# Neighbourhood attention: half copy ahead of the second exponential, projection tiles spread over a pair, first tiles in front, last pair's output written in place

## The chip, the cores and the metric

One core of a Trainium2 chip runs the whole kernel in one launch. The time is that of the device in microseconds, measured over several executions; one further execution is recorded by the profiler. TensorE (PE, its weight loads PEld) multiplies, VectorE (DVE), ScalarE (ACT) and GpSimd (POOL) work on tiles, SyncE (SP) issues the transfers.

## What is computed

A trunk of two layers over 1024 latent tokens (a grid of 16 rows by 64 columns) and 256 context tokens, 1024 channels, float32. Layer 0 mixes tokens with a short convolution, layer 1 with a neighbourhood attention of 16 heads; each layer has a SwiGLU feed-forward part behind it. The change is in layer 1's attention:

```python
qkv = hl @ w_qkv
s_win = einsum('bhqd,bhrqcd->bhqrc', q_r, k_win) * scale + bias   # 8 rows x 16 columns round the query
s_ctx = einsum('bhqd,bkhd->bhqk', q_r, k_ctx) * scale             # all 256 context tokens
p = softmax(concatenate([s_win, s_ctx]), axis=-1)
o = einsum(p_win, v_win) + einsum(p_ctx, v_ctx)
yl = o @ w_o
```

## The kernel before

Every matrix product is made of three matmuls (high by high, low by high, high by low), so each operand is kept as a rounded high part and a low rest.

The attention stage goes over 8 pairs of heads (`i`). A pair has 8 units (`u`): four groups of 256 queries for each of the two heads; units 0 to 3 are head 0, units 4 to 7 head 1. The two blocks of 128 queries in a unit are `ab` 0 and 1. Pair 0 and the last two stand written out, pairs 1 to 5 are a loop.

For a unit TensorE makes the scores (L1498); VectorE adds the bias and mask and takes the maximum (`bias_scores`, L2652); ScalarE makes the exponential and its sum (`exponentials`, L2014); VectorE inverts the sum and GpSimd normalises (L2924). TensorE then transposes the probabilities in three groups (`turn`, L1512; groups are counted 0 to 23 over a pair), ScalarE and VectorE copy each group out as `pt_hi` (L2020) and `pt_lo` (L2663), and TensorE multiplies with the values (`values`, L1527). The result lies in two column halves of PSUM: ScalarE copies one (`half`, o_half, L2026), VectorE adds the other (`head_sum`, o_sum, L2673), ScalarE rounds the sum (`out_high`, o_st_hi, L2033), GpSimd takes the rest (`out_low`, o_st_lo, L2934), and SyncE stores both in `o_dram` (`store_o`, L837). They are loaded back a pair at a time (`load_o`, L843) for the output projection (L1094).

TensorE's free time in a pair is filled with the next pair's projections: five tiles of 24 matmuls (0: 256 context keys; 1 and 3: the first and last 512 keys; 2 and 4: the first and last 512 queries). `QK_CHUNKS` says at which groups how many matmuls of which tile run (`fill`, L1468), always in PSUM bank 7, and `QK_DRAINED` at which group ScalarE (`qk_high`, L1998) and VectorE (`qk_low`) take a finished tile out to `stage_hi` and `stage_lo`. SyncE stores the stage (`store_qk`, L788) and loads the parts back: head 0 first, late keys, late queries, then head 1 (`load_head1`, L802 and L796). There is one stage, so that

```python
at_least(act, qk_out, 32 * (NQK * i + n))   # qk_high: the tile before has been stored
```

stands in front of each drain. Tile 0 is made two pairs ahead, tiles 1 to 4 one pair ahead. `PANEL_AT` says behind which units ScalarE and GpSimd split the next weight panel (`split_hi`, w_hi, L1655).

The order on each engine is that in which its code is written: an instruction that waits holds up all behind it on its engine, and SyncE's loads wait likewise.

Of the kernel before, what the change touches and what calls it, by code (L numbers as in the profile page):

```python
# [15 lines left out]
ALU = mybir.AluOpType  # L16
# [27 lines left out]
def trunk(nc, x_t, ctx_t, c_t, mod_panels, mod_rest, mod_bias, norm_gains, conv_panels, conv_taps, ffn_panels,  # L44
# [21 lines left out]
    with ExitStack() as ctx:  # L66
# [268 lines left out]
        o_most_in, o_last_in = sem("o_most_in"), sem("o_last_in")  # L335
# [132 lines left out]

        def value_bank(i, u):
# [112 lines left out]
        def _(sp):  # L582
# [285 lines left out]
            store_qk(0, Q_LAST)  # L868
            load_late_queries0(0)
# [3 lines left out]
            def attention(i, panels=True, heads=True):  # L873

                first = isinstance(i, int) and i == 0
                if panels:
                    load_qk_panel(i + 2, 0)
                    load_qk_panel(i + 2, 1)
                elif heads:
                    for s in range(2):  # L880
                        load_panel("wo", s, 0, wo_panels[s])
                load_v(i, 1)
                if not first:
                    store_o(i - 1, UNITS - 1)
                if not heads:
                    load_o(2)
                if heads:
                    load_bias(i + 1, 0)
                store_o(i, 0)
                if heads:  # L890
                    store_qk(i + 1, 1)
                else:
                    load_o(3)
                store_o(i, 1)
                if heads:
                    store_qk(i + 1, 2)
                    load_head0(i + 1)
                else:
                    load_o(4)
                store_o(i, 2)  # L900
                if not heads:
                    load_o(5)
                store_o(i, 3)
                if heads:
                    store_qk(i + 1, K_LAST)
                    load_v(i + 1, 0)
                    load_bias(i + 1, 1)
                    load_late_keys0(i + 1)
                else:
                    load_o(6)  # L910
                store_o(i, 4)
                if heads:
                    store_qk(i + 1, Q_LAST)
                    load_late_queries0(i + 1)
                store_o(i, 5)
                if heads:
                    load_head1(i + 1)
                if heads and not panels:
                    load_o(0)
                if not heads:  # L920
                    sp.wait_ge(s_ready, 2 * UNITS * PAIRS)
                    for s in (2, 3):
                        load_panel("wo", s, 0, wo_panels[s])
                store_o(i, 6)
                if panels:
                    store_qk(i + 2, 0)
                elif heads:
                    load_o(1)
# [11 lines left out]
            store_o(PAIRS - 1, UNITS - 1)  # L940
            for side in o_out:
                sp.wait_ge(side, 16 * UNITS * PAIRS)
            for dst, dram in zip((o_hi, o_lo), o_dram):
                sp.dma_start(dst[:, PAIRS - 1].bitcast(F32), dram[PAIRS - 1]).then_inc(o_last_in, 16)
# [37 lines left out]
        def _(pe):  # L982
# [490 lines left out]
            for n in range(K_LAST):  # L1473
                if FIRST_BANKS[n] == V_REST_BANK:
                    pe.wait_ge(rest_ready, 2 * MORE_GROUPS + V_LAST)
                qk_matmuls(0, n, FIRST_BANKS[n], 0, QK_MATMULS)
            v_tile(V_LATE)
            v_tile(V_LATE + 1)
            qk_matmuls(0, K_LAST, FIRST_BANKS[K_LAST], 0, QK_MATMULS)
# [81 lines left out]
            pe.wait_ge(v_lo_done, len(V_ORDER) + 4)  # L1561
            pe.wait_ge(qk_lo_done, K_LAST)
            for ab in range(2):
                scores(0, 0, ab)
            qk_matmuls(0, Q_LAST, FIRST_BANKS[Q_LAST], 0, QK_MATMULS)
            scores(0, 1, 0)
            qk_matmuls(1, 0, QK_BANK, 0, QK_MATMULS)
            pe.wait_ge(attn_consts, 5)
            pe.wait_ge(qk_lo_done, K_LAST + 1)
            turn(0, 0, 0)  # L1570
            turn(0, 0, 1)
            scores(0, 1, 1)
            pe.wait_ge(qk_lo_done, NQK)
# [16 lines left out]
            def last_pair(kb):  # L1590
                if kb == PAIRS - 2:
                    pe.wait_ge(o_last_in, 32)
# [52 lines left out]
        def _(act):  # L1645
# [355 lines left out]
            for n in range(K_LAST):  # L2001
                qk_high(0, n, FIRST_BANKS[n])
            v_high(V_LATE)
            v_high(V_LATE + 1)
            qk_high(0, K_LAST, FIRST_BANKS[K_LAST])
            split_hi("qk", 1, 1)
# [21 lines left out]
            def out_high(i, u):  # L2028

                h0 = DH * (u % 2)  # L2030
                act.wait_ge(sum_done, UNITS * i + u + 1)
                at_least(act, o_out[u % 2], 16 * UNITS * i + 32 * (u // 2))
                act.activation(o_st_hi[h0:h0 + DH, :].bitcast(F32R), o_sum[h0:h0 + DH, :],  # L2033
                               ACT.Copy).then_inc(o_hi_done, 1)
# [31 lines left out]
            act.activation(warm[:], eps_col[:], ACT.Exp)  # L2066
# [3 lines left out]
            qk_high(0, Q_LAST, FIRST_BANKS[Q_LAST])  # L2070
            split_hi("qk", 0, 1)
# [43 lines left out]
        def _(dve):  # L2115
# [516 lines left out]
            for table in tables:  # L2632
                for first in (ZERO0, ZERO1):
                    dve.memset(table[:, first:first + TC], 0.0).then_inc(attn_consts, 1)
            v_low(V_LATE)
            v_low(V_LATE + 1)
            qk_low(0, K_LAST, FIRST_BANKS[K_LAST])
# [28 lines left out]
            def head_sum(i, u):  # L2666

                n = UNITS * i + u
                h0 = DH * (u % 2)
                dve.wait_ge(half_done, n + 1)  # L2670
                at_least(dve, o_hi_done, n - 1)
                at_least(dve, o_lo_done, n - 1)
                dve.tensor_tensor(o_sum[h0:h0 + DH, :], psum[0:DH, value_bank(i, u), 0:2 * P], o_half[0:DH, :],  # L2673
                                  ALU.add).then_inc(sum_done, 1)

            def attention(i, reach):
# [9 lines left out]
                for u in range(UNITS):  # L2686
# [22 lines left out]
            qk_low(0, Q_LAST, FIRST_BANKS[Q_LAST])  # L2709
            bias_scores(0, 1, 0)  # L2710
            qk_low(1, 0)
            bias_scores(0, 1, 1)
# [39 lines left out]
        def _(pool):  # L2752
# [174 lines left out]
            def out_low(i, u, started):  # L2927


                h0 = DH * (u % 2)  # L2930
                if h0:
                    pool.wait_ge(probs_done, started)
                pool.wait_ge(o_hi_done, UNITS * i + u + 1)
                pool.tensor_tensor(o_st_lo[h0:h0 + DH, :].bitcast(F32R), o_sum[h0:h0 + DH, :],  # L2934
                                   o_st_hi[h0:h0 + DH, :], ALU.subtract).then_inc(o_lo_done, 1)
                if h0:
# [23 lines left out]
            split_lo("qk", 1, 1)  # L2960
            normalise(0, 0, 0)
            normalise(0, 0, 1)
            split_lo("qk", 0, 1)
# [7 lines left out]
            for side in o_out:  # L2971
                pool.wait_ge(side, 16 * UNITS * PAIRS)
# [65 lines left out]
```

## Time and profile before

| | us |
|---|---|
| median of 3 runs (lowest, highest) | 2870.51 (2864.2, 2871.42) |
| the profiled execution | 2871.17 |
| its span, first to last instruction | 2869.4 |

In that span PE is busy 2758.6 us (96%), DVE 1933.0 (67%), POOL 1094.4 (38%), ACT 952.4 (33%); the mean granted clock of TensorE is 0.988 of full speed. The chain of work that ended last lies on PE for 82% of the span. The attention stage runs from about 1570 us (the last projections ahead of it) to 2057 us (the start of the output projection).

### The profile page before, as it was taken

Reading aid. Unit: us, or ns where it says so; the run is one execution under the profiler, and the core shown is the slowest. Engines: PE = TensorE matmul, PEld = TensorE weight load, DVE = VectorE, ACT = ScalarE, POOL = GpSimd, SP = SyncE. Lnnn points to the kernel's source line nnn. Section 1 sums busy time; section 2 is a strip of 40 time slices with the busy share of each in tenths; the row PEclk is TensorE's granted clock in tenths of the full one; section 3 lists DMA queues with packets and bytes.
Section 4 is the critical chain, followed back from the end, with each engine's and each line's share of the span. In section 5 each row is a group of like instructions: output and inputs, shape, how many; then the busy total and the mean of one; then the engine's idle time right before and its main releaser. Section 6 shows DMA issues by size and latency. Waiting matters only on the chain.

```text
span 2869.4 us, 42078 instructions
## 1 busy us (share of the span) xinstructions
PE 2758.6 (96%) x14290; PEld 2287.9 (80%) x14290; DVE 1933.0 (67%) x2826; ACT 952.4 (33%) x1678; POOL 1094.4 (38%) x792
## 2 busy tenths in 40 slices
PE   6999999899999999999999999999899999999998
PEld 3888888677788888889988788888777778888885
DVE  4777675777777777764765356556547877777777
ACT  4211111522222222234641366666413222222223
POOL 1212111124756556510001345455312575656552
PEclk9999999999999999999999999999999999999999
DMA  6322221031111111168567556556830111111111
GB/s 246 119 67 68 85 69 30 21 132 52 45 58 51 50 52 51 51 227 277 171 200 195 164 182 189 163 179 180 281 102 26 48 52 51 51 55 47 51 58 66
DMA packets 192341, 305.98 MB, mean 107 GB/s; under 512 B 61424, under 2 KB 125936, under 8 KB 192240
## 3 DMA queue, kind: packets, MB, share of 16 engines
q1 hardware_dynamic: 192240, 304.64, 32.8%
q8 instruction: 63, 1.03, 0.1%
q14 instruction: 38, 0.31, 0.0%
HBM read 255.28 MB, written 52.82 MB: 107 GB/s over the span
## 4 chain that ended last, share of the span: by engine, by line
PE 82%; DVE 4%; issue 3%; SPq 3%; ACT 3%; DMA 2%; POOL 2%; ACTq 0%; DVEq 0%; POOLq 0%
PE psum L1283 22%; PE psum L1135 19%; PE psum L1094 16%; PE psum L1468 6%; PE psum L1333 4%; PE psum L1421 3%; PE psum L1344 2%; PE psum L1527 2%; PE psum L1121 2%; PE psum L1498 2%; PE psum L1512 1%; ACT probs L2014 1%; SPq L662 1%; DVE residual L2239 1%; SPq L602 1%
## 5 line engine op out<-in xcount | busy, mean ns | idle before, releaser
L2239 DVE SCALAR_TENSOR_TENSOR residual<-psum,modulation,residual 128x512 f32<-128x512 f32 x896 | 639.5, 729 | 387.1 <-PE psum L1135 383.7
L2780 POOL TENSOR_TENSOR w_lo<-raw,w_hi 128x1024 fp32r<-128x1024 f32 x118 | 297.1, 2526 | 919.1 <-ACT w_hi L1655 914.4
L1135 PE MATMUL psum<-prod_hi,w_hi 128*128 128x512 f32 x896 | 350.2, 391 | 15.2 <-DVE residual L2239 10.5
L1135 PE MATMUL psum<-prod_lo,w_hi 128*128 128x512 f32 x896 | 343.5, 383 | 0.0
L1135 PE MATMUL psum<-prod_hi,w_lo 128*128 128x512 f32 x896 | 343.3, 383 | 0.0
L2813 POOL TENSOR_TENSOR w_lo<-raw,w_hi 128x512 fp32r<-128x512 f32 x175 | 259.4, 1482 | 209.6 <-ACT w_hi L1818 209.6
L1655 ACT ACTIVATE w_hi<-raw 128x1024 fp32r<-128x1024 f32 x186 | 194.0, 1057 | 429.4 <-PE psum L1094 173.2
L1283 PE MATMUL psum<-act_hi,w_hi 128*128 128x512 f32 x700 | 273.5, 391 | 6.1 <-POOL w_lo L2813 5.9
L1283 PE MATMUL psum<-act_hi,w_lo 128*128 128x512 f32 x700 | 272.6, 389 | 0.0
L1283 PE MATMUL psum<-act_lo,w_hi 128*128 128x512 f32 x700 | 272.5, 389 | 0.0
L1135 PEld LDWEIGHTS psum<-prod_hi,w_hi 128*128 128x128 f32 x896 | 168.3, 188 | 74.6 <-DVE residual L2239 33.9
L1818 ACT ACTIVATE w_hi<-raw 128x512 fp32r<-128x512 f32 x175 | 109.4, 626 | 344.8 <-PE psum L1283 343.7
L1094 PE MATMUL psum<-act_hi,w_hi 128*128 128x512 f32 x728 | 195.8, 369 | 8.4 <-POOL w_lo L2780 3.8
L1135 PEld LDWEIGHTS psum<-prod_hi,w_lo 128*128 128x128 f32 x896 | 168.5, 188 | 33.9
L1094 PE MATMUL psum<-act_lo,w_hi 128*128 128x512 f32 x728 | 195.0, 368 | 0.0
L1094 PE MATMUL psum<-act_hi,w_lo 128*128 128x512 f32 x728 | 194.8, 368 | 0.0
L1135 PEld LDWEIGHTS psum<-prod_lo,w_hi 128*128 128x128 f32 x896 | 168.7, 188 | 28.3
L2451 DVE TENSOR_TENSOR part<-psum,part 128x512 f32<-128x512 f32 x245 | 167.3, 683 | 33.7 <-ACT part L1873 31.2
L2663 DVE TENSOR_TENSOR pt_lo<-psum,pt_hi 128x512 fp32r<-128x512 f32 (+1 forms) x192 | 111.0, 579 | 99.5 <-ACT pt_hi L2020 99.0
L1094 PEld LDWEIGHTS psum<-act_hi,w_hi 128*128 128x128 f32 x728 | 131.1, 189 | 36.8 <-issue 5.7
L1283 PEld LDWEIGHTS psum<-act_hi,w_hi 128*128 128x128 f32 x700 | 131.4, 188 | 36.3 <-POOL w_lo L2813 8.6
L1283 PEld LDWEIGHTS psum<-act_hi,w_lo 128*128 128x128 f32 x700 | 131.4, 188 | 27.8
(262 smaller groups left out, 6167.5 us busy)
## 6 DMA issues: line engine op xcount, KB each, us to landing
raw<-ffn_panels SPq DMA_DIRECT2D x198, 512.0 KB, 3.3
raw<-conv_panels SPq DMA_DIRECT2D x32, 512.0 KB, 6.0
rest_in<-mod_rest SPq DMA_DIRECT2D x40, 384.0 KB, 4.3
more_row<-mod_panels SPq DMA_DIRECT2D x48, 256.0 KB, 2.7
v_st<-v_dram SPq DMA_DIRECT2D x32, 320.0 KB, 4.8
mod_in<-mod_rest SPq DMA_DIRECT2D x24, 384.0 KB, 5.8
mod_early<-mod_panels SPq DMA_DIRECT2D x16, 512.0 KB, 15.2
raw<-qk_panels SPq DMA_DIRECT2D x16, 512.0 KB, 5.7
```

The source lines that it names most:

```text
L1094: mm = pe.matmul(psum[:, bank + b, 0:tn], w[:, s, kb, :], acts[h][:, kb, t0:t0 + tn], start=(kb == 0 and n == 0), stop=(kb == KB - 1 and n ...
L1135: mm = pe.matmul(psum[:, 6 + r % 2 if bank is None else bank, 0:tn], w[:, s, ob, :], h[:, t0:t0 + tn], start=(n == 0), stop=(n == 2))
L1283: mm = pe.matmul(psum[:, SEVEN_BANKS[n], :], w[:, where // 2, (where % 2) * KQ + q, :], moving[b][q], start=first, stop=last)
L1333: mm = pe.matmul(psum[:, bank, 0:TC], w[:, s, kb, :], h[:, kb, CTX], start=(kb == 0 and n == 0), stop=(kb == KB - 1 and n == 2))
L1468: mm = pe.matmul(psum[:, bank, 0:tn], w[:, s, kb, :], h[:, kb, t0:t0 + tn], start=(r == 0), stop=(r == QK_MATMULS - 1))
L1655: act.activation(panel(w_hi, s), raw[:, s], ACT.Copy).then_inc(hi_done[s], 1)
L1818: act.activation(quad(w_hi, where), source, ACT.Copy).then_inc(block_hi, 1)
L2239: dve.scalar_tensor_tensor(out=residual[:, ob, t0:t0 + tn], in0=psum[:, 6 + r % 2 if bank is None else bank, 0:tn], scalar=modulation[:, g ...
L2451: dve.tensor_tensor(part[:, out, :], psum[:, SEVEN_BANKS[n], :], part[:, other, :], ALU.add).then_inc(partial_dve, 1)
L2663: dve.tensor_tensor(pt_lo[:, at:at + n], psum[:, 4 + (group0[u] + g) % 2, 0:n], pt_hi[:, at:at + n], ALU.subtract).then_inc(pt_lo_done, 1)
L2780: pool.tensor_tensor(panel(w_lo, s), raw[:, s], panel(w_hi, s), ALU.subtract).then_inc(lo_done[s], 1)
L2813: pool.tensor_tensor(quad(w_lo, where), source, quad(w_hi, where), ALU.subtract).then_inc(block_lo, 1)
```

## The change

It does five things. (1) In each unit ScalarE copies the half, and VectorE adds the head sum, one place earlier: ahead of the second exponential and of the second pt_lo. (2) The chunk table, the drains and the panel splits get new groups. (3) SyncE's order inside a pair is written anew. (4) Ahead of pair 0 all five first tiles are projected in front of the last two value tiles, tile 4 in bank 1. (5) In the last pair out_high and out_low write straight into `o_hi` and `o_lo`, with no store and load; the loads of pairs 2 to 6 are issued together.

```diff
+        def staged(i, u):
+            rows = staged_rows(i, u)
+            if isinstance(i, int) and i == PAIRS - 1:
+                q0 = 2 * P * (u % 4)
+                return rows, o_hi[rows, i, q0:q0 + 2 * P], o_lo[rows, i, q0:q0 + 2 * P]
+            return rows, o_st_hi[rows, :].bitcast(F32R), o_st_lo[rows, :].bitcast(F32R)
-        FIRST_BANKS = (2, 3, 4, 5, PV_BANK)
+        FIRST_BANKS = (2, 3, 4, 5, 1)
-        QK_CHUNKS = {**chunks(1, 1, 0, (6, 6, 6, 6)), **chunks(1, 2, 5, (8, 8, 8)), **chunks(1, 3, 9, (6, 6, 6, 6)),
-                     **chunks(1, 4, 14, (8, 8, 8)), **chunks(2, 0, 18, (5, 5, 5, 5, 4))}
-        QK_DRAINED = {4: (1, 1), 8: (1, 2), 13: (1, 3), 17: (1, 4), 23: (2, 0)}
-        PANEL_AT = {4: 1, 6: 0}
+        QK_CHUNKS = {**chunks(1, 1, 0, (6, 6, 6, 6)), **chunks(1, 2, 5, (5, 5, 5, 5, 4)), **chunks(1, 3, 11, (5, 5, 5, 5, 4)),
+                     **chunks(1, 4, 17, (8, 8, 8)), **chunks(2, 0, 21, (12, 12))}
+        QK_DRAINED = {4: (1, 1), 10: (1, 2), 16: (1, 3), 20: (1, 4), 23: (2, 0)}
+        PANEL_AT = {5: 1, 6: 0}
...
             load_head0(0)
+            store_qk(0, K_LAST)
+            load_late_keys0(0)
+            store_qk(0, Q_LAST)
+            load_late_queries0(0)
             sp.wait_ge(rest_summed, MORE_GROUPS + V_LAST)
+            load_v(0, 0)
             store_v(V_LATE)
             store_v(V_LATE + 1)
-            store_qk(0, K_LAST)
-            load_late_keys0(0)
-            load_v(0, 0)
...
-                store_o(i, 5)
-                if heads:
-                    load_head1(i + 1)
...
+                load_bias(i + 1, 0)
+                store_qk(i + 1, 1)
+                store_o(i, 0)
+                store_o(i, 1)
+                store_qk(i + 1, 2)
+                load_head0(i + 1)
+                store_o(i, 2)
+                store_o(i, 3)
+                load_v(i + 1, 0)
+                load_bias(i + 1, 1)
+                store_qk(i + 1, K_LAST)
+                store_o(i, 4)
+                load_late_keys0(i + 1)
+                store_qk(i + 1, Q_LAST)
+                store_o(i, 5)
+                load_late_queries0(i + 1)
                 store_o(i, 6)
+                load_head1(i + 1)
                 if panels:
                     store_qk(i + 2, 0)
...
                     drain(group0[u])
+                    if not (first and u == 0):
+                        half(*before(i, u))
                     if more:
                         exponentials(nxt_i, nxt_u, 1)
                     pt_high(i, u, 1)
-                    if not (first and u == 0):
-                        half(*before(i, u))
...
+                    if not (first and u == 0):
+                        head_sum(*before(i, u))
                     pt_low(i, u, 1)
                     if not (last and u == UNITS - 1):
                         invert(nxt_i, nxt_u, 1)
-                    if not (first and u == 0):
-                        head_sum(*before(i, u))
```

The order of SyncE's queue at the end of a pair, in the prologue copy of the loop (line 837 stores an output unit, 802 and 796 load head 1, 788 stores a projected tile). Before:

```order
L788 DMA q_dram<-stage_hi 128x512
L788 DMA q_dram<-stage_lo 128x512
L796 DMA q_st<-q_dram 64x512 x2
L837 DMA o_dram<-o_st_hi 64x256
L837 DMA o_dram<-o_st_lo 64x256
L802 DMA k_hi<-k_dram 64x1280 x2
L802 DMA k_lo<-k_dram 64x1280 x2
L796 DMA q_st<-q_dram 64x1024 x2
L837 DMA o_dram<-o_st_hi 64x256
L837 DMA o_dram<-o_st_lo 64x256
L788 DMA k_dram<-stage_hi 128x256
L788 DMA k_dram<-stage_lo 128x256
```

After (lines 850, 815, 809 and 801 are the same functions):

```order
L801 DMA q_dram<-stage_hi 128x512
L801 DMA q_dram<-stage_lo 128x512
L850 DMA o_dram<-o_st_hi 64x256
L850 DMA o_dram<-o_st_lo 64x256
L809 DMA q_st<-q_dram 64x512 x2
L850 DMA o_dram<-o_st_hi 64x256
L850 DMA o_dram<-o_st_lo 64x256
L815 DMA k_hi<-k_dram 64x1280 x2
L815 DMA k_lo<-k_dram 64x1280 x2
L809 DMA q_st<-q_dram 64x1024 x2
L801 DMA k_dram<-stage_hi 128x256
L801 DMA k_dram<-stage_lo 128x256
```

The late queries and head 1's six transfers have moved behind one more output store each, and the tile's store at the end now follows head 1's last load directly.

ScalarE in unit 1 of the last pair. Before:

```order
L2020 ACTIVATE pt_hi<-psum 128x512
L2014 ACTIVATE probs,stats<-neg_s,stats 128x640
L2020 ACTIVATE pt_hi<-psum 128x256
L2026 ACTIVATE o_half<-psum 64x256
L2020 ACTIVATE pt_hi<-psum 128x512
L2033 ACTIVATE o_st_hi<-o_sum 64x256
L2014 ACTIVATE probs,stats<-neg_s,stats 128x640
```

After:

```order
L2007 ACTIVATE probs,stats<-neg_s,stats 128x640
L2013 ACTIVATE pt_hi<-psum 128x512
L2019 ACTIVATE o_half<-psum 64x256
L2007 ACTIVATE probs,stats<-neg_s,stats 128x640
L2013 ACTIVATE pt_hi<-psum 128x256
L2013 ACTIVATE pt_hi<-psum 128x512
L2027 ACTIVATE o_hi<-o_sum 64x256
```

The o_half copy stands ahead of the second exponential of the unit, and out_high writes `o_hi` in place of the stage.

TensorE where the first scores of pair 0 are made. Before (the 512-wide tile behind the scores is the last query tile):

```order
L1468 MATMUL psum<-act_hi,w_lo 128x512
L1498 MATMUL psum<-k_hi,q_st 128x256
L1498 MATMUL psum<-k_lo,q_st 128x256
L1498 MATMUL psum<-k_hi,q_st 128x256
L1498 MATMUL psum<-k_lo,q_st 128x256
L1498 MATMUL psum<-k_hi,q_st 128x256
L1498 MATMUL psum<-k_lo,q_st 128x256
L1498 MATMUL psum<-k_hi,q_st 128x384
L1498 MATMUL psum<-k_lo,q_st 128x384
L1468 MATMUL psum<-act_hi,w_hi 128x512
L1468 MATMUL psum<-act_lo,w_hi 128x512
```

After (the rows of line 1415 are the last value tile):

```order
L1415 MATMUL psum<-v_more_lo,act_hi 128x512
L1493 MATMUL psum<-k_hi,q_st 128x256
L1493 MATMUL psum<-k_lo,q_st 128x256
L1493 MATMUL psum<-k_hi,q_st 128x256
L1493 MATMUL psum<-k_lo,q_st 128x256
L1493 MATMUL psum<-k_hi,q_st 128x256
L1493 MATMUL psum<-k_lo,q_st 128x256
L1493 MATMUL psum<-k_hi,q_st 128x384
L1493 MATMUL psum<-k_lo,q_st 128x384
L1493 MATMUL psum<-k_hi,q_st 128x256
L1493 MATMUL psum<-k_lo,q_st 128x256
L1493 MATMUL psum<-k_hi,q_st 128x384
```

The last query tile no longer stands behind the first scores; the scores of units 0 and 1 follow the value tiles together.

## Rows read from the trace of the kernel before

**Rows 1.** Windows: us, busy PE PEld DVE ACT POOL, clock, DMA share, GB/s.

```profile
1650.00:2000.00 350.00, 336.82 (x2190) 299.73 (x2188) 207.83 (x535) 219.41 (x499) 169.71 (x188) 1.00 0.59 178
```

**Rows 2.** Timeline, weight loads: first value matmul of two pairs; brackets: idle before.

```profile
1787.59 0.19 PEld L1527 LDWEIGHTS psum<-pt_hi,v_st 128*128 128x128 f32 x1 [0.75 <-DVE o_sum L2673]
...
1843.22 0.19 PEld L1527 LDWEIGHTS psum<-pt_hi,v_st 128*128 128x128 f32 x1 [0.75 <-DVE o_sum L2673]
```

**Rows 3.** Waits of the weight loads in that pair: total, times, longest.

```profile
PEld psum L1527 <- DVE o_sum L2673: 2.2, 3, 0.8
...
PEld psum L1512 <- DVE pt_lo L2663: 0.9, 2, 0.7
```

**Rows 4.** Timeline of TensorE, prologue: the first late scores.

```profile
1616.01 0.55 PE L1498 MATMUL psum<-k_hi,q_st 128*128 128x256 f32 x1 [5.73 <-issue]
```

**Rows 5.** Timeline of the weight loads: last pair, output projection.

```profile
2019.80 0.71 PEld L1512 LDWEIGHTS psum<-ident,probs 128*128 128x128 f32 x4 [4.95 <-DVE pt_lo L2663]
...
2056.32 0.30 PEld L1094 LDWEIGHTS psum<-o_hi,w_hi 128*128 128x128 f32 x2 [1.41 <-DMA o_lo<-o_dram]
```

**Rows 6.** Windows after four holes (columns as in rows 1).

```profile
752.00:757.00 5.00, 5.00 (x24) 4.12 (x23) 2.85 (x4) 1.62 (x3) 3.44 (x3) 1.00 0.08 31
...
1616.00:1621.50 5.50, 5.49 (x19) 4.81 (x20) 0.83 (x2) 0.63 (x2) 1.01 (x2) 0.50 1.02 248
...
2019.80:2024.20 4.40, 4.40 (x20) 4.30 (x21) 3.06 (x9) 2.88 (x7) 2.20 (x3) 0.50 1.04 416
...
2140.50:2145.00 4.50, 4.50 (x22) 1.80 (x22) 0.33 (x2) 0.97 (x2) 0.00 (x0) 0.51 0.01 4
```

**Rows 7.** Timeline of ScalarE in the steady pair, units 0, 1, 6.

```profile
1791.28 0.82 ACT L2014 ACTIVATE probs<-neg_s,stats 128x640 f32<-128x640 f32 x1
...
1793.10 0.38 ACT L2026 ACTIVATE o_half<-psum 64x256 f32<-64x256 f32 x1
...
1795.16 0.60 ACT L1998 ACTIVATE stage_hi<-psum 128x512 fp32r<-128x512 f32 x1 [1.68 <-PE psum L1468]
...
1832.43 1.06 ACT L1655 ACTIVATE w_hi<-raw 128x1024 fp32r<-128x1024 f32 x1
```

**Rows 8.** Timeline of SyncE's queue, end of the steady pair.

```profile
1836.62 1.16 SPq L802 DMA_DIRECT2D k_hi<-k_dram  x2
...
1842.76 0.44 SPq L788 DMA_DIRECT2D k_dram<-stage_lo  x1
```

**Rows 9.** Transfers issued 1841 to 1843.2 us: KB, us to landing.

```profile
k_dram<-stage_lo SPq DMA_DIRECT2D x1, 128.0 KB, 4.9
```

**Rows 10.** Timeline of SyncE's queue, prologue.

```profile
1608.10 0.43 SPq L788 DMA_DIRECT2D q_dram<-stage_lo  x1
...
1613.84 1.23 SPq L802 DMA_DIRECT2D k_hi<-k_dram  x2
...
1618.30 0.43 SPq L788 DMA_DIRECT2D k_dram<-stage_lo  x1
```

**Rows 11.** Transfers issued 1617.6 to 1618.8, then 1808 to 1810 us.

```profile
k_dram<-stage_lo SPq DMA_DIRECT2D x1, 128.0 KB, 6.5
...
q_dram<-stage_hi SPq DMA_DIRECT2D x1, 256.0 KB, 2.1
```

**Rows 12.** Timeline of ScalarE, prologue.

```profile
1612.75 0.39 ACT L1998 ACTIVATE stage_hi<-psum 128x256 fp32r<-128x256 f32 x1 [5.46 <-DMA q_dram<-stage_lo]
```

**Rows 13.** Timeline of ScalarE, last pair.

```profile
2017.31 0.42 ACT L2033 ACTIVATE o_st_hi<-o_sum 64x256 fp32r<-64x256 f32 x1 [5.13 <-DMA o_dram<-o_st_lo]
```

**Rows 14.** Timeline of TensorE, last pair: values of units 3 and 7.

```profile
2025.92 0.36 PE L1527 MATMUL psum<-pt_hi,v_st 128*128 128x256 f32 x1
...
2042.16 0.36 PE L1527 MATMUL psum<-pt_hi,v_st 128*128 128x256 f32 x1
```

**Rows 15.** Timeline of TensorE: two holes outside the attention stage.

```profile
751.27 0.50 PE L1283 MATMUL psum<-act_hi,w_hi 128*128 128x512 f32 x1 [1.67 <-POOL w_lo L2813]
...
2140.49 1.31 PE L1199 MATMUL psum<-ones,mod_acc 128*128 128x1 f32 x6 [2.21 <-DVE modulation L2298]
```

More of the change, by code:

```diff
@@ L334, in trunk @@
         o_out = [sem("o_out0"), sem("o_out1")]
-        o_most_in, o_last_in = sem("o_most_in"), sem("o_last_in")
+        o_most_in = sem("o_most_in")
         residual_out = sem("residual_out")
@@ L467, in trunk, with staged_rows @@
         QK_BANK, PV_BANK = 7, 6
+        def staged_rows(i, u):
+            h0 = DH * (u // 4 if isinstance(i, int) and i == PAIRS - 1 else u % 2)
+            return slice(h0, h0 + DH)
+        def staged(i, u):
[4 more added lines that the diff above has]
+            return rows, o_st_hi[rows, :].bitcast(F32R), o_st_lo[rows, :].bitcast(F32R)
         def value_bank(i, u):
@@ L859, in _ @@
             load_head0(0)
+            store_qk(0, K_LAST)
+            load_late_keys0(0)
+            store_qk(0, Q_LAST)
+            load_late_queries0(0)
             sp.wait_ge(rest_summed, MORE_GROUPS + V_LAST)
+            load_v(0, 0)
             store_v(V_LATE)
             store_v(V_LATE + 1)
-            store_qk(0, K_LAST)
-            load_late_keys0(0)
-            load_v(0, 0)
             for n in range(V_STAGES):
                 sp.wait_ge(v_out[n], 32 * len(V_ORDER) // V_STAGES)
-            store_qk(0, Q_LAST)
-            load_late_queries0(0)
             load_head1(0)
@@ L885, in attention @@
                 if not heads:
-                    load_o(2)
-                if heads:
[L888 to L914, printed above, removed]
-                store_o(i, 5)
-                if heads:
-                    load_head1(i + 1)
-                if heads and not panels:
-                    load_o(0)
-                if not heads:
+                    for pair in range(2, PAIRS - 1):
+                        load_o(pair)
                     sp.wait_ge(s_ready, 2 * UNITS * PAIRS)
@@ L923, in attention @@
                         load_panel("wo", s, 0, wo_panels[s])
+                    return
+                load_bias(i + 1, 0)
[14 more added lines that the diff above has]
+                load_late_queries0(i + 1)
                 store_o(i, 6)
+                load_head1(i + 1)
                 if panels:
                     store_qk(i + 2, 0)
-                elif heads:
+                else:
+                    load_o(0)
                     load_o(1)
@@ L939, in _ @@
             load_residual(1)
[L940 to L944, printed above, removed]
             for kb in range(2, KB):
@@ L1471, in qk_matmuls @@
                     mm.then_inc(qk_ready, 1)
-            for n in range(K_LAST):
+            for n in range(NQK):
                 if FIRST_BANKS[n] == V_REST_BANK:
                     pe.wait_ge(rest_ready, 2 * MORE_GROUPS + V_LAST)
+                if n == Q_LAST:
+                    pe.wait_ge(v_lo_done, V_LATE + 2)
                 qk_matmuls(0, n, FIRST_BANKS[n], 0, QK_MATMULS)
@@ L1478, in _ @@
             v_tile(V_LATE + 1)
-            qk_matmuls(0, K_LAST, FIRST_BANKS[K_LAST], 0, QK_MATMULS)
             def scores(i, u, ab):
@@ L1560, in attention @@
                         values(i, u, g)
-            pe.wait_ge(v_lo_done, len(V_ORDER) + 4)
-            pe.wait_ge(qk_lo_done, K_LAST)
+            pe.wait_ge(qk_lo_done, NQK)
             for ab in range(2):
                 scores(0, 0, ab)
-            qk_matmuls(0, Q_LAST, FIRST_BANKS[Q_LAST], 0, QK_MATMULS)
-            scores(0, 1, 0)
+            for ab in range(2):
+                scores(0, 1, ab)
+            pe.wait_ge(v_lo_done, len(V_ORDER) + 4)
             qk_matmuls(1, 0, QK_BANK, 0, QK_MATMULS)
             pe.wait_ge(attn_consts, 5)
-            pe.wait_ge(qk_lo_done, K_LAST + 1)
             turn(0, 0, 0)
             turn(0, 0, 1)
-            scores(0, 1, 1)
-            pe.wait_ge(qk_lo_done, NQK)
             attention(0, 2)
@@ L1591, in last_pair @@
                 if kb == PAIRS - 2:
-                    pe.wait_ge(o_last_in, 32)
+                    pe.wait_ge(o_lo_done, UNITS * PAIRS)
             pe.wait_ge(o_most_in, 32 * (PAIRS - 1))
@@ L1999, in qk_high @@
                                scale=(SCALE, 1.0)[s]).then_inc(qk_hi_done, 1)
-            for n in range(K_LAST):
+            for n in range(NQK):
                 qk_high(0, n, FIRST_BANKS[n])
+                if n >= K_LAST:
+                    split_hi("qk", QK_TILES[n][0], 1)
+            act.activation(warm[:], eps_col[:], ACT.Exp)
             v_high(V_LATE)
             v_high(V_LATE + 1)
-            qk_high(0, K_LAST, FIRST_BANKS[K_LAST])
-            split_hi("qk", 1, 1)
             def exponentials(i, u, ab):
@@ L2028, in out_high @@
             def out_high(i, u):
-                h0 = DH * (u % 2)
+                rows, high, _ = staged(i, u)
                 act.wait_ge(sum_done, UNITS * i + u + 1)
-                at_least(act, o_out[u % 2], 16 * UNITS * i + 32 * (u // 2))
-                act.activation(o_st_hi[h0:h0 + DH, :].bitcast(F32R), o_sum[h0:h0 + DH, :],
-                               ACT.Copy).then_inc(o_hi_done, 1)
+                if not (isinstance(i, int) and i == PAIRS - 1):
+                    at_least(act, o_out[u % 2], 16 * UNITS * i + 32 * (u // 2))
+                act.activation(high, o_sum[rows, :], ACT.Copy).then_inc(o_hi_done, 1)
             def attention(i, reach):
@@ L2065, in attention @@
                         split_hi(phase, PANEL_AT[u], n)
-            act.activation(warm[:], eps_col[:], ACT.Exp)
             act.wait_ge(attn_consts, 5)
@@ L2069, in _ @@
             exponentials(0, 0, 1)
-            qk_high(0, Q_LAST, FIRST_BANKS[Q_LAST])
-            split_hi("qk", 0, 1)
             qk_high(1, 0)
@@ L2634, in _ @@
                     dve.memset(table[:, first:first + TC], 0.0).then_inc(attn_consts, 1)
+            for n in range(K_LAST, NQK):
+                qk_low(0, n, FIRST_BANKS[n])
             v_low(V_LATE)
             v_low(V_LATE + 1)
-            qk_low(0, K_LAST, FIRST_BANKS[K_LAST])
             dve.wait_ge(attn_consts, 5)
@@ L2668, in head_sum @@
                 n = UNITS * i + u
-                h0 = DH * (u % 2)
+                others = 0 if isinstance(i, int) and i == PAIRS - 1 else 1
                 dve.wait_ge(half_done, n + 1)
-                at_least(dve, o_hi_done, n - 1)
-                at_least(dve, o_lo_done, n - 1)
-                dve.tensor_tensor(o_sum[h0:h0 + DH, :], psum[0:DH, value_bank(i, u), 0:2 * P], o_half[0:DH, :],
+                at_least(dve, o_hi_done, n - others)
+                at_least(dve, o_lo_done, n - others)
+                dve.tensor_tensor(o_sum[staged_rows(i, u), :], psum[0:DH, value_bank(i, u), 0:2 * P], o_half[0:DH, :],
                                   ALU.add).then_inc(sum_done, 1)
@@ L2708, in _ @@
             invert(0, 0, 1)
-            qk_low(0, Q_LAST, FIRST_BANKS[Q_LAST])
             bias_scores(0, 1, 0)
+            bias_scores(0, 1, 1)
             qk_low(1, 0)
-            bias_scores(0, 1, 1)
             attention(0, 2)
@@ L2927, in out_low @@
             def out_low(i, u, started):
-                h0 = DH * (u % 2)
-                if h0:
+                rows, high, low = staged(i, u)
+                if rows.start:
                     pool.wait_ge(probs_done, started)
                 pool.wait_ge(o_hi_done, UNITS * i + u + 1)
-                pool.tensor_tensor(o_st_lo[h0:h0 + DH, :].bitcast(F32R), o_sum[h0:h0 + DH, :],
-                                   o_st_hi[h0:h0 + DH, :], ALU.subtract).then_inc(o_lo_done, 1)
-                if h0:
+                pool.tensor_tensor(low, o_sum[rows, :], high.bitcast(F32), ALU.subtract).then_inc(o_lo_done, 1)
+                if rows.start:
                     pool.wait_ge(o_lo_done, UNITS * i + u + 1)
@@ L2960, in _ @@
             split_lo("qk", 1, 1)
+            split_lo("qk", 0, 1)
             normalise(0, 0, 0)
             normalise(0, 0, 1)
-            split_lo("qk", 0, 1)
             attention(0, 2)
@@ L2971, in _ @@
             for side in o_out:
-                pool.wait_ge(side, 16 * UNITS * PAIRS)
+                pool.wait_ge(side, 16 * UNITS * (PAIRS - 1))
             for s in (2, 3):
```

## Prediction, made without the result

> **What bounds the kernel now.** The change touches only the attention stage, roughly 1570 to 2057 us, so I read that stage first by its busy times, then by the waits of TensorE, then pair by pair. Over 350 us of it TensorE is busy 336.8 us at full clock, VectorE 208, ScalarE 219 and GpSimd 170 [rows 1]: TensorE sets the time, and only its idle time and its slow clock can be won. The other engines matter by what they hold back.
>
> A steady pair takes 1843.22 − 1787.59 = 55.63 us [rows 2]. Inside it the weight loads wait 2.2 us for o_sum (three times) and 0.9 us for pt_lo (twice) [rows 3], so 52.5 us is work. I call the start of a pair's first value matmul V(0); 1787.59 and 1843.22 are two of them. Three larger holes lie outside the steady pairs: 5.73 us ahead of the scores at 1616.01 [rows 4], 4.95 us in the last pair at 2019.80 and 1.41 us in the output projection at 2056.32 [rows 5]. After the first two the clock is granted at 0.50, its lower level of 1.2 GHz, for 5.5 and 4.4 us [rows 6]; at 2.4 GHz that work would have taken half, so the slow clock cost 2.7 and 2.2 us more.
>
> **Part 1, half copy and head sum moved forward.** ScalarE runs the second exponential (1791.28, 0.82) before the 0.38 us o_half copy (1793.10), although TensorE waits for the sum made from that copy [rows 7]. Moved ahead of the second exponential, the copy is done about a microsecond earlier, more than the longest wait of 0.8, so I remove all 3.1 us [rows 3]. What comes late instead is that exponential's chain: 0.38 on ScalarE and a sum of like length on VectorE, then GpSimd's normalise, at whose end TensorE transposes the next unit. By the new order TensorE has just enough other work (about 3 us) in front of that transpose in all units but unit 5. I charge 0.4 a pair; bounds 0 and 0.8 (two delays of about 0.4, both exposed).
>
> **Part 2, tiles spread.** TensorE's work is the same 24 matmuls a tile; only their places move. One place gets tight. The last query tile is now finished in unit 6, and ScalarE then has in a row its drain (0.60), the previous unit's out_high (0.42), a panel split (1.06), an exponential (0.82) and a pt_hi of the drain's width (0.60), with VectorE's pt_lo (taken as 0.7) behind: 4.2 us [rows 7, 13]. Counted in the new order, TensorE has 3.5 us of work until it transposes the third group of unit 7, which needs that pt_lo. With the hops I charge 0.9; bounds 0 and 1.5 (the split and the out_high wholly exposed).
>
> **Part 3, SyncE's order at a pair's end, which decides.** Before, head 1's loads start at 1836.62, 6.6 us ahead of the next V(0), because they stand ahead of store_o(i,6); the store of the next pair's first key tile follows at 1842.76 and lands 4.9 later, at 1847.7 [rows 8, 9]. After, head 1's six transfers (1.83 MB) stand behind store_o(i,6). That store waits for GpSimd's low half of unit 6, which is late in unit 7, so I put their start at V(0) − 0.4. The key store is now queued behind all of them at once. The trace has exactly this order in the prologue: head 1 from 1613.84, the key store at 1618.30, landed 6.5 us later at 1624.8 [rows 10, 11]. That is 11.0 us after head 1's start; the steady pair's 1836.62 to 1847.7 is 11.1. So the store will land near V(0) + 10.3 (allowing 9.8 to 10.8).
>
> Who waits for it? ScalarE's next qk_high: it may not overwrite the stage before the store has landed. Such a wait stands in the trace: ScalarE was idle 5.46 us at 1612.75 for the query store issued at 1608.10 [rows 10, 12]. The next pair's second key tile is drained at 1795.16 = V(0) + 7.57 [rows 7]. ScalarE is therefore held about 2.7 us, with pt_hi of the same unit, the next half copy and exponentials queued behind it, and TensorE stops where its next projection chunk needs the drained bank. I charge 2.5 us a pair; bounds 0 (if head 1 starts 3 us earlier than I count) and 3.5.
>
> The Trainium skill, DMA: Bandwidth & Descriptors, section "Queues, rings and completion order", says that each transfer engine consumes the descriptors of one issuer's ring in order. By it the small store cannot overtake the loads, and the stall stays; could it overtake, it would land some 2 us after its issue and rival A's time would follow. The trace agrees with the page: 6.5 us behind the loads against 2.1 us for a store that finds the queue empty [rows 11].
>
> Late queries and head 1's own arrival have spare time: head 1 is first needed in unit 2's scores, a little over 11 us behind V(0), so both go at nothing; with that cover gone they would cost 1 to 2 us a pair.
>
> Steady pair: 52.5 + 0.4 + 0.9 + 2.5 = 56.3, a loss of 0.7, five times: **−3.5**.
>
> **Part 4, prologue.** The late queries' tile is projected and stored in front, so the 5.73 us hole and its 2.7 us of slow clock [rows 4, 6] go: 8.4. VectorE now drains the last two value tiles before the first bias_scores, and the scores of unit 1 wait for those; I charge 1.1 (0 to 3). Gain **+7.3**. Pair 0 then gets the stall of part 3, and its head 1 loads still wait for the last value tiles' stores; it has only the waits of part 1 to give. By the same sum, with a stall of 2.9: **−1.1**.
>
> **Part 5, last pair in place.** out_high no longer waits for stores (5.13 us at 2017.31 on o_dram [rows 13]), so the 4.95 hole and its 2.2 go. But these units have no projection work to hide behind: undisturbed ones take (2042.16 − 2025.92)/4 = 4.06 us [rows 14], and with the exponential behind the half copy the chain from one unit's values to the next one's transposes grows by up to 0.8. I take 4.5 a unit for seven (3.1 more), 1.2 for the first one's probabilities and 0.8 for head 1's arrival: 7.1 − 3.1 − 2.0 = **+2.0**; bounds 0 and +6. Pair 6 loses its fill in unit 7 yet has the stall and the panel split: **−1.1**. The load of the last pair's o disappears, and its 1.41 wait [rows 5] with it, since the first projection column needs that pair only last: **+1.4**.
>
> **Sum.** 7.3 − 1.1 − 3.5 − 1.1 + 2.0 + 1.4 = 5.0. The profiled execution took 2871.17 us and lies 0.66 above the median of the three, 2870.51; so 2866.2 for a like profile, **2865.5** for the median. That is 0.17% less, and 0.3% (8.6 us) is about what can be told from no change here.
>
> **Rivals.**
> A: the key store does not hold ScalarE, because head 1 starts 3 us earlier than I count or the queue runs faster (the output stores ahead of it are fewer). Then a steady pair takes 53.8, 1.8 less than now; 7.3 + 1.4 + 5 × 1.8 + 1.4 + 2.0 + 1.4 = 22.5: 2848. For it: the schedule only has to slip 3 us. Against it: 11.0 us in two places of the trace.
>
> B, the other side: the stall is there, and TensorE's idle time of 2.2 to 2.7 us brings the clock to 0.50 in each of seven pairs. Idle of 1.67 us at 751.27 was followed by clock 1.00, idle of 2.21 at 2140.49 by 0.51 [rows 6, 15]; the latter stands between tiny matmuls, which speaks less for a dense stage. Each drop would cost what it cost at 2019.80, 2.2 to 2.7, part of it hidden by chain waits: 7 × 2.3 = 16, so 2881.5. It decides where one idle stretch passes a length somewhere between 1.67 and 2.21 us, or beyond. The Trainium skill, TensorE: Matmul & The Clock Gate, section "Why this matters for your kernels", warns only of gaps longer than the stall computed here. By that rule B does not happen; the row at 1.67 agrees with it, the one at 2.21 differs.
>
> C: the last pair and the prologue give their upper bounds (+4 and +1) and the stall is half: 5.0 + 5 + 7 × 1.2 = 18.4: 2852. It needs three things at once.
>
> **How the numbers follow.** Stall as computed without a drop in clock 0.45 (2858 to 2872); A 0.30; B 0.17; C 0.08. Faster by over 0.3% (below 2861.9): all of A and C and a little of the first, 0.41. Slower (above 2879.1): most of B, 0.15. The rest, 0.44, is the same. The range runs from A's 2847 to just short of B's, 2880; the likeliest case alone holds 2858 to 2872.
>
> **What the profile would show.** Right: no o_sum rows among TensorE's waits; ScalarE's qk_high idle 2 to 3 us on DMA k_dram<-stage in every pair; a steady pair of about 56.3; the first V(0) near 1614; no hole in the last pair. Wrong: pairs at 53.8 with no such idle time (A); clock 0.50 after a hole of 2 us in each pair (B); late queries or the third group of unit 7 costing more than I charge.

## The result

| kernel | median, us | ratio to before, 95% interval |
|---|---|---|
| before | 2870.12 (5 runs) | |
| changed | 2884.81 (2884.12 to 2885.37, 5 runs) | 1.0056 [1.0043, 1.0069] |

The change makes the kernel 0.56% slower, outside the range of the prediction and on the side of rival B. The profiled execution took 2884.3 us. First the page of the profile after: the span, the busy times and the chain that ended last.

```profile
span 2882.5 us, 42050 instructions
...
PE 2766.0 (96%) x14290; PEld 2293.4 (80%) x14290; DVE 1929.3 (67%) x2826; ACT 956.2 (33%) x1678; POOL 1091.8 (38%) x792
...
PE 79%; SPq 5%; DVE 4%; DMA 4%; issue 3%; POOL 3%; ACT 2%; POOLq 0%; ACTq 0%; DVEq 0%
```

The same row of the chain for the kernel before:

```profile
PE 82%; DVE 4%; issue 3%; SPq 3%; ACT 3%; DMA 2%; POOL 2%; ACTq 0%; DVEq 0%; POOLq 0%
```

TensorE is busy 7.4 us longer with the same 14290 matmuls, which points to a slower clock (the windows below show it), and SyncE's queue and the transfers now hold 9% of the chain (SPq 5%, DMA 4%), against 5% before. The same V(0) as in the prediction, the first value weights of a pair, for three pairs of the loop:

```profile
1792.36 0.19 PEld L1522 LDWEIGHTS psum<-pt_hi,v_st 128*128 128x128 f32 x1
...
1850.76 0.19 PEld L1522 LDWEIGHTS psum<-pt_hi,v_st 128*128 128x128 f32 x1
...
1907.79 0.19 PEld L1522 LDWEIGHTS psum<-pt_hi,v_st 128*128 128x128 f32 x1
```

One pair takes 58.40 us, the next 57.03, against 55.63 [rows 2]. The idle time of 0.75 us ahead of these rows is gone, as part 1 was to do. What the weight loads wait for in the first of the two pairs (line 1462 is the projection, 1507 the transposes):

```profile
PEld psum L1462 <- DVE stage_lo L2615: 2.4, 1, 2.4
PEld psum L1507 <- issue: 1.1, 3, 0.6
PEld psum L1507 <- DVE pt_lo L2654: 1.0, 1, 1.0
```

The o_sum rows of [rows 3] are gone; a wait of 2.4 us on stage_lo is new. It can be followed back through the next pair: SyncE's queue, then the landing of the second of the two stores at its end, then ScalarE, then TensorE.

```profile
1850.56 1.15 SPq L815 DMA_DIRECT2D k_hi<-k_dram  x2
...
1855.05 0.37 SPq L801 DMA_DIRECT2D k_dram<-stage_lo  x1
```

```profile
k_dram<-stage_lo SPq DMA_DIRECT2D x1, 128.0 KB, 6.3
```

```profile
1861.34 0.60 ACT L1990 ACTIVATE stage_hi<-psum 128x512 fp32r<-128x512 f32 x1 [3.47 <-DMA k_dram<-stage_lo]
```

Head 1 starts at V(0) − 0.2, the key store goes out behind it at 1855.05 and lands at 1861.35, that is V(0) + 10.6, and ScalarE starts its drain in that instant. Start and landing lie within 0.3 us of those of part 3. What then happened to TensorE is in its rows behind the stall, one for each of the seven pairs that have it (the duration of the first matmul, then the idle time ahead of it):

```profile
1628.80 0.50 PE L1462 MATMUL psum<-act_hi,w_hi 128*128 128x512 f32 x1 [3.19 <-DVE stage_lo L2615]
...
1687.22 0.49 PE L1462 MATMUL psum<-act_hi,w_hi 128*128 128x512 f32 x1 [2.23 <-DVE stage_lo L2615]
...
1745.82 0.62 PE L1462 MATMUL psum<-act_hi,w_hi 128*128 128x512 f32 x1 [1.83 <-DVE stage_lo L2615]
...
1804.45 0.79 PE L1462 MATMUL psum<-act_hi,w_hi 128*128 128x512 f32 x1 [2.29 <-DVE stage_lo L2615]
...
1862.72 0.50 PE L1462 MATMUL psum<-act_hi,w_hi 128*128 128x512 f32 x1 [2.15 <-DVE stage_lo L2615]
...
1919.73 0.51 PE L1462 MATMUL psum<-act_hi,w_hi 128*128 128x512 f32 x1 [2.13 <-DVE stage_lo L2615]
...
1978.32 0.79 PE L1462 MATMUL psum<-act_hi,w_hi 128*128 128x512 f32 x1 [2.27 <-DVE stage_lo L2615]
```

And the 6 us from four of these rows on, as windows (the third number from the right is the granted clock):

```profile
1745.82:1751.82 6.00, 6.00 (x28) 5.15 (x29) 3.89 (x11) 3.07 (x8) 1.65 (x3) 0.72 0.76 287
...
1804.45:1810.45 6.00, 6.00 (x30) 5.16 (x31) 4.00 (x11) 3.27 (x9) 1.75 (x3) 0.75 0.77 289
...
1862.71:1868.71 6.00, 5.99 (x36) 5.11 (x37) 5.17 (x14) 4.47 (x11) 2.73 (x4) 1.00 0.79 298
...
1919.73:1925.73 6.00, 6.00 (x28) 5.21 (x29) 4.03 (x11) 3.11 (x9) 1.78 (x3) 0.72 0.76 283
```

Six of the seven stretches average 0.72 to 0.75, one 1.00. A mean of 0.72 over 6 us is 1.7 us of lost work. The pair without the drop is the one of 57.03 us; the others of the loop take 58.2 to 59.0.

Two more stretches at the lower clock stand at the end of the stage, in pair 6 and in the last pair. The holes, then the windows behind them:

```profile
2018.13 0.66 PE L1507 MATMUL psum<-ident,probs 128*128 128x128 f32 x4 [2.09 <-DVE pt_lo L2654]
...
2054.40 0.63 PE L1507 MATMUL psum<-ident,probs 128*128 128x128 f32 x4 [1.67 <-POOL probs L2914]
```

```profile
2018.13:2024.13 6.00, 5.92 (x34) 5.27 (x35) 3.99 (x12) 4.36 (x12) 5.46 (x7) 0.72 0.38 94
...
2056.66:2060.07 3.41, 3.14 (x14) 2.66 (x12) 1.23 (x3) 1.10 (x3) 0.72 (x1) 0.50 0.00 0
```

The whole stage, in the terms of the prediction (plus is time lost):

| stretch | forecast, us | measured, us |
|---|---|---|
| first projection matmul to V(0) of pair 0 | −7.3 | −6.3 (51.6 to 45.3) |
| pair 0 | +1.1 | +3.4 (56.0 to 59.4) |
| pairs 1 to 5 | +3.5 | +13.1 (277.9 to 291.0) |
| pair 6 | +1.1 | +4.3 (53.2 to 57.5) |
| last pair, V(0) to the output projection | −2.0 | −0.7 (38.0 to 37.3) |
| from there to the end | −1.4 | −2.4 (823.9 to 821.5) |

The remaining +1.7 lies ahead of the stage, in work that the change does not touch. The sum is 13.1 us, the difference of the two spans. The output projection starts with its first weight load, at 2045.50 us before and 2060.98 after; the 2057 us given for it ahead of the prediction is about where it waits for the last pair's part (2056.32 in [rows 5]).

### The profile page after: what moved, and what is told of

Same layout as the page of the kernel before. It is cut to its first block, busy times and chain, and to the rows that moved or that the text cites. A ratio compares the mean times of both kernels' runs of the same rounds, so it can differ in the third digit from the quotient of the medians.

```text
span 2882.5 us, 42050 instructions
## 1 busy us (share of the span) xinstructions
PE 2766.0 (96%) x14290; PEld 2293.4 (80%) x14290; DVE 1929.3 (67%) x2826; ACT 956.2 (33%) x1678; POOL 1091.8 (38%) x792
## 4 chain that ended last, share of the span: by engine, by line
PE 79%; SPq 5%; DVE 4%; DMA 4%; issue 3%; POOL 3%; ACT 2%; POOLq 0%; ACTq 0%; DVEq 0%
PE psum L1277 22%; PE psum L1129 19%; PE psum L1088 16%; PE psum L1462 4%; PE psum L1327 4%; PE psum L1415 3%; PE psum L1115 2%; PE psum L1338 2%; DMA k_dram<-stage_lo 2%; PE psum L1522 2%; PE psum L1507 1%; PE psum L1493 1%; POOL w_lo L2770 1%; SPq L815 1%; SPq L675 1%
## 5 line engine op out<-in xcount | busy, mean ns | idle before, releaser
L2914 POOL TENSOR_SCALAR probs<-probs,stats 128x640 f32<-128x640 f32 (+1 forms) x128 | 98.9, 774 | 162.3 <-DVE stats L2649 159.6
```

## The experiments

The theory after the result: the store queued behind head 1 costs each pair a stall of about 2.4 us (as forecast) and in most pairs a further 1.7 us of halved clock (rival B). The rivals: the spread tiles or the later exponential make the pairs long; or the slow clock belongs to the burst of transfers and not to TensorE's idle time.

Steady pair means the mean of pairs 2 to 5, V(0) to V(0); last pair means V(0) to the first weights of the output projection. Both are read from the one profiled execution of a kernel, which need not be its median: that of head1_early took 2862.5 us. In the comparisons of the experiments the kernel before has its own runs on the same chip, and each ratio is to those.

| kernel | median, us | ratio, 95% interval | steady pair | last pair |
|---|---|---|---|---|
| before | | | 55.6 | 38.0 |
| changed | 2884.81 | 1.0056 [1.0043, 1.0069] | 58.0 | 37.3 |
| head1_early | 2858.97 | 0.9964 [0.9953, 0.9975] | 54.5 | 37.4 |
| store_fifth | 2870.73 | 1.0007 [0.9998, 1.0017] | 56.0 | 36.9 |
| half_only | 2860.47 | 0.9971 [0.9961, 0.9981] | 53.7 | 42.8 |
| last_in_place | 2862.07 | 0.9975 [0.9965, 0.9984] | 55.6 | 31.4 |
| old_tables | 2867.47 | 0.9992 [0.9982, 1.0002] | 56.0 | 35.6 |
| last_old_order | 2855.31 | 0.9955 [0.9939, 0.9971] | 54.6 | 31.4 |
| panel_u7 | 2869.04 | 0.9999 [0.9990, 1.0009] | 55.7 | 39.8 |
| combined | 2845.99 | 0.9920 [0.9906, 0.9933] | 53.7 | 31.4 |

**head1_early.** The changed kernel with two lines of SyncE's order exchanged.

```diff
                 load_late_queries0(i + 1)
-                store_o(i, 6)
                 load_head1(i + 1)
+                store_o(i, 6)
```

> The changed kernel with head 1's loads ahead of store_o(i,6), so that the key store no longer stands right behind them. Theory (the store queued behind head 1 holds ScalarE, TensorE's idle 2.3 us follows, and the clock at 0.50 behind it costs some 1.7 us more): no wait of TensorE on stage_lo, clock 1.00 through the steady pairs, a pair of about 54.4 in place of 58.3, in all 2884.8 - 7 x 4.0 = 2857. Rival (the spread tiles and the later exponential make the pair long, the stall only shows it): other waits grow in its place, 2875 or more.

Measured 2858.97, steady pairs of 54.5. The waits of the weight loads in one pair, and the window of that pair with its clock:

```profile
PEld psum L1507 <- DVE pt_lo L2654: 1.0, 1, 1.0
PEld psum L1507 <- issue: 0.9, 2, 0.6
```

```profile
1837.20:1891.70 54.50, 53.27 (x351) 47.48 (x349) 32.51 (x85) 35.04 (x80) 26.99 (x31) 1.00 0.59 181
```

No stage_lo, clock 1.00. The place of one store in a queue is worth 26 us, and turns the whole change from 0.56% slower to 0.36% faster than the kernel before. Against the pair without a drop, 57.0 − 54.5 = 2.5 us is the stall without a slow clock. The edit leaves the order ahead of pair 0 as it was, and pair 0 keeps its stall, here with no drop behind it:

```profile
1627.59 0.50 PE L1462 MATMUL psum<-act_hi,w_hi 128*128 128x512 f32 x1 [2.94 <-DVE stage_lo L2615]
```

```profile
1627.59:1633.59 6.00, 6.00 (x36) 5.12 (x37) 5.17 (x14) 4.46 (x11) 2.67 (x4) 1.00 0.73 272
```

**store_fifth.** The changed kernel with the key store moved up by one transfer only, ahead of the last of head 1's six (`between` is `store_qk`, called for tile 0 of pair i + 2).

```diff
             def load_queries(i, b, t0, tn, landed, between=None, at=0):
                 for part in range(2):
+                    if between is not None and part == 1:
+                        between(at, 0)
```

> The changed kernel with the key store ahead of the last of head 1's six transfers (256 KB of 1.83 MB). By the transfers' rate the store lands some 1.1 us earlier, and TensorE's idle time falls from 2.3 to about 1.2 us. Theory (the clock falls only behind an idle stretch of about 2 us): clock 1.00 in all pairs, 7 x (1.1 + 1.7) less, 2865. Rival (the slow clock belongs to the burst of transfers or to any stall): 0.50 stays, 7 x 1.1 less, 2877.

Measured 2870.73 and steady pairs of 56.0. The weight loads behind the stall in two pairs, and the window of one of these pairs:

```profile
1742.61 0.19 PEld L1464 LDWEIGHTS psum<-act_hi,w_hi 128*128 128x128 f32 x1 [1.27 <-DVE stage_lo L2617]
...
1798.69 0.19 PEld L1464 LDWEIGHTS psum<-act_hi,w_hi 128*128 128x128 f32 x1 [1.29 <-DVE stage_lo L2617]
```

```profile
1731.70:1787.70 56.00, 53.62 (x351) 47.52 (x349) 32.47 (x85) 34.85 (x79) 26.68 (x30) 1.00 0.57 175
```

The same burst of transfers and the same stall, shorter by 1.1 us, and the clock stays at 1.00 in pairs 1 to 5. That speaks against the burst: it is there, and the clock does not fall. The slow clock comes with the longer idle time, though not each time, as pair 0 of head1_early shows. 256 KB out of the way give 14 us. The total lies 5.7 us above the theory's 2865, which counted seven pairs: the edit leaves pair 0 as it was, and there 3.63 us of idle at 1629.04 were again followed by a lower clock (0.72 over 6 us).

**half_only.** The kernel before with part 1 alone (the two moves shown in the diff of the change: half ahead of the second exponential, head sum ahead of the second pt_low).

> The kernel before with part 1 alone, the half copy and the head sum moved forward. Theory: the o_sum waits of 2.2 us a pair go, waits of about 0.9 a pair for the later exponential's chain come, so 1.2 to 1.5 less in each of eight pairs: 2858 to 2861. Rival (the later exponential costs as much as the earlier sum gives, above all in the last pair with no projection work): 2868 or more.

Measured 2860.47. Steady pairs fall from 55.6 to 53.7; the waits in one of them:

```profile
PEld psum L1512 <- DVE pt_lo L2663: 0.9, 2, 0.7
PEld psum L1512 <- issue: 0.3, 1, 0.3
```

The o_sum rows are gone and only 0.3 us is new. But the last pair rises from 38.0 to 42.8: the first theory is right for seven pairs, the rival for the eighth.

**last_in_place.** The kernel before with part 5 alone (`staged`, the direct writes, the loads of pairs 2 to 6 together, no last store and load).

> The kernel before with the last pair's output written in place alone (no store and load, the loads of pairs 2 to 6 together). Theory: the 4.75 us hole, the 2.2 us of slow clock behind it and the 1.4 us wait in the output projection go, about 1 us of waits for probabilities comes: 2862 to 2864. Rival (the last pair is bound by the chain through ScalarE and GpSimd, the hole only collects it): at most 2 us less, 2868 or more.

Measured 2862.07, as the theory has it; the last pair takes 31.4 us instead of 38.0. The first rows of that pair and of the output projection:

```profile
2008.42 0.19 PEld L1540 LDWEIGHTS psum<-pt_hi,v_st 128*128 128x128 f32 x1 [0.81 <-DVE o_sum L2686]
...
2039.87 0.30 PEld L1107 LDWEIGHTS psum<-o_hi,w_hi 128*128 128x128 f32 x2 [1.15 <-issue]
```

**last_old_order.** head1_early with the old order of half and head sum in the last pair alone.

```diff
-                    if not (first and u == 0):
+                    if not last and not (first and u == 0):
                         half(*before(i, u))
                     if more:
                         exponentials(nxt_i, nxt_u, 1)
                     pt_high(i, u, 1)
+                    if last:
+                        half(*before(i, u))
```

> The changed kernel with head 1's loads ahead of store_o(i,6), and with the half copy and head sum of the last pair alone back behind the second exponential and second pt_lo. Theory (without projection work the chain exponential, normalise, transpose is what a unit waits for, so the exponential must go first): the last pair takes 31.4 us as in last_in_place instead of 37.4, 2853. Rival (head 1's arrival and the burst of loads make it long): 36 to 37 us, 2858.

Measured 2855.31, with the last pair at 31.4 as forecast, from 37.4 in head1_early. The waits of the weight loads on the transposes in that last pair, first in head1_early:

```profile
PEld psum L1507 <- issue: 7.4, 6, 1.4
PEld psum L1507 <- DVE pt_lo L2654: 3.8, 6, 1.8
```

then in last_old_order:

```profile
PEld psum L1507 <- issue: 3.4, 6, 0.9
PEld psum L1507 <- DVE pt_lo L2656: 2.5, 5, 0.8
```

So parts 1 and 5 work against each other: in place the last pair could take 31.4 us, and the moved half copy puts it back to 37.4. The total came out 2 us above the forecast. The gain in the last pair is 6.0 us in the profiled executions, 3.7 us by the medians. Part of it is clock, how much is not shown: in head1_early the last pair ends at the lower clock, in last_old_order it runs at 1.00 throughout. The window from head1_early:

```profile
2032.23:2037.00 4.77, 3.51 (x14) 3.03 (x14) 1.85 (x5) 1.79 (x6) 0.73 (x1) 0.50 0.00 0
```

**old_tables.** head1_early with the chunk, drain and panel tables of the kernel before.

> The changed kernel with head 1's loads ahead of store_o(i,6) and with the chunk, drain and panel tables of the kernel before. Theory (the spread tables cost the waits of 0.58 us ahead of unit 6's transposes and 0.95 us in unit 7 that stand in each pair of head1_early, less some that come back): steady pairs of 53.7 in place of 54.5, 2853. Rival (the tables cost nothing, the waits belong to the moved half copy): pairs stay at 54.5, 2859.

A miss on both sides: pairs of 55 to 58 us. New waits appear, on stage_lo (1.72 us at 1720.37), on the queries' load (2.51 at 1789.02) and on stats, and the clock falls behind the first two. It looks as if the tables and SyncE's order belong together: with the tiles drained earlier, their stores and loads still stand behind store_o of later units. No run separates that. As a test of the tables it is inconclusive. The price of tables and order together comes from last_old_order and combined, which run the same half copies: 54.6 against 53.7, 0.9 us a pair.

**panel_u7.** head1_early with `PANEL_AT = {5: 1, 7: 0}`.

> The changed kernel with head 1's loads ahead of store_o(i,6), and the second panel split moved from behind unit 6 to behind unit 7. Theory (that split on ScalarE is what unit 7's third transposes wait for): the wait of 0.95 us in each pair and of 2.4 us in pair 6 go, 7 to 8 us less, 2851. Rival (the split holds up the next pair's first exponentials and SyncE's panel loads instead): 2857 or more.

Measured 2869.04: the rival. The wait of 0.95 us in unit 7 is gone, but at the start of the next pair two others stand in its place:

```profile
1841.05 0.42 PEld L1507 LDWEIGHTS psum<-ident,probs 128*128 128x128 f32 x4 [0.53 <-DVE pt_lo L2654]
...
1845.20 0.42 PEld L1507 LDWEIGHTS psum<-ident,probs 128*128 128x128 f32 x4 [1.35 <-issue]
```

The split is what unit 7 waits for, yet a place one unit later is worse. Most of the rest of the 10 us lies in pair 0 (60.8 us against 57.7 in head1_early) and in the last pair, each with one stretch at the lower clock more.

**combined.** The changed kernel with the old tables and the old order of SyncE in a pair, the last pair's half copies as in last_old_order, and in the prologue:

```diff
-            load_head1(0)
             store_qk(1, 0)
+            load_head1(0)
```

> Parts 1, 4 and 5 with what the runs so far speak against taken out: tables and SyncE's order in a pair as before the change, the last pair's half copies behind the second exponential, and in the prologue the key store ahead of head 1's loads. Theory (the terms add up): first V(0) near 1615.5, pairs 0 to 5 at 53.8, pair 6 at 52, last pair 31.4, output projection from about 2021: 2841 to 2844. Rival (pair 0 keeps a stall, or the prologue's gain goes with the store's new place): 2848 or more.

Measured 2845.99 us, ratio 0.9920 [0.9906, 0.9933], faster than both kernels. Steady pairs 53.7 (1778.29 to 1832.03 in the rows below), the last pair 31.4, the output projection from 2023.4.

```profile
1778.29 0.19 PEld L1522 LDWEIGHTS psum<-pt_hi,v_st 128*128 128x128 f32 x1
...
1832.03 0.19 PEld L1522 LDWEIGHTS psum<-pt_hi,v_st 128*128 128x128 f32 x1
```

It is 2 us above the range expected: pair 0 takes 55.7, since a stall of 1.3 us on stage_lo is left there. That part of the rival held.

## Why the prediction was wrong

**The step that failed is the choice between the likeliest case and rival B: the sum put the clock behind the stall at nothing.** I put the stall at 2.5 us a pair with the clock unharmed (0.45) and gave the halved clock 0.17. The stall was right in place, cause and size: key store landed at V(0) + 10.6 against 10.3 forecast, ScalarE's drain 3.0 us later than before against 2.7, TensorE 2.5 us lost. (The forecast's own terms, a start at V(0) − 0.4 and a landing 11.0 behind it, give 10.6 and not 10.3.) The clock then fell in six of seven pairs, 1.7 us each, 10 us in all. Without them, by estimate (2884.8 − 10.2), the result would have been about 2874.6, inside the range. Two rows bore on it: idle of 1.67 us with clock 1.00 and of 2.21 us with 0.51 [rows 6, 15]. The computed stall of 2.2 to 2.7 reached or passed the second, and I set that row aside because of the tiny matmuls around it. It was the better guide. The page TensorE: Matmul & The Clock Gate of the Trainium skill, section "Why this matters for your kernels", spoke for the case that I chose; it warns of gaps longer than the 1.83 to 2.29 us of five rows that a lower clock followed, and these differ from it.

That the key store would wait behind the loads held: 6.3 us to its landing. The 2.1 us set beside it as that of an empty queue [rows 11] belong to a store with two 64 KB output stores just ahead of it (issued at 1807.67 and 1808.26, landed about 2 us later).

**Part 1** was right for the steady pairs: the 2.2 us for o_sum went. My 0.4 for the later exponential's chain was high with the old tables (0.3 new in half_only) and low with the new ones (0.36 and 0.58 in head1_early).

**Part 2** was mis-sized by a little: I charged 0.9 for unit 7's third transposes and measured 0.95; with the two waits just named the pair holds 1.9 us of waits instead of the 1.3 of parts 1 and 2. That is 0.6 a pair, some 4 us over seven pairs. It does not take the result past B's 2881.5: pairs 0 to 5 lost 16.5 us, less than B's 18.4 (3.5 + 1.1 + 6 × 2.3). What lies past B is 1.0 us less won in the prologue, 0.9 more lost in pair 6, 1.3 less won in the last pair and the 1.7 ahead of the stage, against 1.0 more won from the output projection on.

**Part 3's** decisive claim is shown: exchanging two lines removes stall and slow clock together in the loop's pairs.

**Part 4** was sized well (6.3 for 7.3); pair 0 paid its stall (3.2 us idle against 2.9 charged) and a drop of the clock (3.4 for 1.1).

**Part 5**: the hole of 4.95 us went, and the lengthening of the units by the half copy took nearly all of it back. I had seen that chain and charged 3.1 us; last_old_order shows 6.0. A part of that is clock again, which the charge left out: the last pair's 1.67 us of idle at 2054.40 was followed by 0.50.

**Rival A** did not happen: head 1 started 0.2 us ahead of V(0), and A needed some 3.4. **Rival C** did not either.

## What to carry to other kernels

A store that frees a buffer is best not queued right behind a bulk load, even if the load is the larger transfer; moving it ahead of one of six transfers gave 14 us here. Find who waits for its landing, and count the landing from the start of everything queued in front. When a computed stall of TensorE is near the length at which the trace has shown a lower clock, add the clock to its price; here it was 1.7 us on a stall of 2.4, in six pairs of seven. An order that is right where projection work covers the chain (half copy first) can be wrong where nothing covers it.

## What the runs showed that was not expected

The clock's answer to an idle stretch is not one of length alone. Idle times of 1.83, 2.13, 2.23, 2.27 and 2.29 us were each followed by 0.72 to 0.75 over the next 6 us, and one of 2.15 by 1.00; the first slow matmul came at once after some (0.79 us at 1804.45) and later after others (0.49 at 1687.22, with the same 0.72 over 6 us). The stalls of 0.9 to 1.3 us in store_fifth's pairs 1 to 5 never lowered it. The experiments widen the overlap: 2.94 us in pair 0 of head1_early was followed by 1.00, and 2.09 us ahead of the same transposes in pair 6 by 0.72 in head1_early (at 1994.17) and by 1.00 in last_old_order (at 1994.81). Idle of 1.67 us went with 1.00 at 751.27 before the change and with 0.50 at 2054.40 after it. What decides between them stays open, so a stall of this length has a chance of a lower clock, not a fixed price.
